# Seven products instead of eight in the output projection and the first MLP product, in one stream of 36 weight groups

### What is the reference?

```python
h = rms_norm(x, norm1_g);  proj = h @ w_in
q, k, v, qi, ki, wi, p_rw, ga, gb = split_cols(proj, IN_SPLITS)
att = dsa_attention(q, qi, wi * 8 ** -0.5, k_all, v_all, ki_all, ...)   # top-k, softmax
z_a = att @ w_att_out
rw, wkv_T = rwkv7_mix(p_rw, ...);  z_b = rw @ w_rw_out
mixed = sigmoid(ga) * z_a + sigmoid(gb) * z_b
x = x + mixed @ w_out                                # 640 x 1024 by 1024 x 1024
h2 = rms_norm(x, norm2_g)
x = x + square(relu(h2 @ w_ff1)) @ w_ff2             # 1024 x 4096, then 4096 x 1024
y = rms_norm(x, norm_f_g)
```

### What does the change do?

The output projection (4 groups), the first MLP product (16 groups) and the second (16 groups) become one stream of 36 groups of seven Strassen products, and the first MLP product is finished before the second begins. The products come in another order: A11, S1, S2, A12, S3, S4, A22, in three PSUM banks per group, the banks of two tiles taken in turn. The sums S1 and S2 lie in PSUM, S3 and S4 in SBUF; all blocks that the sums read lie in SBUF. VectorE makes the low parts of products 1 and 2 of each group but the first, GpSimd those of the other five. The normalised activations and hidden values are turned into seven operands in stretches of 4 x 320 elements, at the places in the stream that the tables name. Half of the residual goes to DRAM and back. In the first MLP product the result of a product is copied by ScalarE or added by VectorE to SBUF. Before the change a statistic took four matmuls, now two. The core of the diff, with the removed lines (shown above as they were) left out at the "...":

```diff
+FF1, FF2, END = 4, 20, 36
+PAIRS = FF2 - FF1
 A11, A12, A21, A22, S1, S2, S3, S4 = range(8)
...
+FACTOR = (A11, S1, S2, A12, S3, S4, A22)
+BANK = (0, 1, 0, 2, 0, 1, 0)
+FIRST = (True, True, False, True, False, False, False)
+N_B11, N_T1, N_T2, N_B21, N_T3, N_B22, N_T4 = range(7)
+RAW_SLOT = {A11: 2, A12: 1, A21: 3, A22: 0}
+def product(G, n):
+    return PRODUCTS * G + n
+def block_row(G, r):
+    if G < FF1:
+        return U_OUT + 2 * (G + 4 * (r // 2)) + r % 2
+    if G < FF2:
+        i = G - FF1
+        t = 8 * (i // 4) + i % 4 + 4 * (r // 2)
+        return U_FF + FF_UNITS * (t // FF_HALF) + 2 * (t % FF_HALF) + r % 2
+    quarter, g = divmod(G - FF2, 4)
     return U_FF + FF_UNITS * (quarter // 2) + 2 * FF_HALF + 4 * (2 * g + r // 2) + 2 * (quarter % 2) + r % 2
...
+SUM_AT = {(16, 6): (0, N_T1), (17, 6): (0, N_T3), (19, 0): (0, N_T2), (19, 1): (0, N_T4),
+          (21, 0): (1, N_T1), (21, 3): (1, N_T3), (22, 0): (1, N_T2), (22, 3): (1, N_T4),
+          (25, 3): (2, N_T1), (25, 6): (2, N_T3), (26, 3): (2, N_T2), (26, 6): (2, N_T4),
+          (29, 0): (3, N_T1), (29, 3): (3, N_T3), (30, 0): (3, N_T2), (30, 3): (3, N_T4)}
+HIGH_AT = ({(19, n): (0, n) for n in range(PRODUCTS)} | {(23, n): (1, n) for n in range(PRODUCTS)}
+           | {(25, 0): (2, N_B21), (25, 1): (2, N_B22), (26, 0): (2, N_T3), (27, 0): (2, N_B11), (27, 1): (2, N_T1),
+              (27, 2): (2, N_T2), (27, 3): (2, N_T4)}
+           | {(29, 0): (3, N_B11), (29, 1): (3, N_B21), (29, 2): (3, N_B22), (29, 4): (3, N_T1), (29, 6): (3, N_T3),
+              (30, 4): (3, N_T2), (30, 6): (3, N_T4)})
+REST_AT = {(19, 2): (0, N_B11), (19, 3): (0, N_T1), (19, 6): (0, N_T2), (20, 0): (0, N_T3), (20, 1): (0, N_T4),
+           (23, 1): (1, N_B11), (23, 3): (1, N_T1), (23, 6): (1, N_T2), (24, 0): (1, N_T3), (24, 1): (1, N_T4),
+           (27, 1): (2, N_B11), (27, 3): (2, N_T1), (27, 6): (2, N_T2), (28, 0): (2, N_T3), (28, 1): (2, N_T4),
+           (29, 6): (3, N_B11), (30, 6): (3, N_T1), (31, 0): (3, N_T2), (31, 3): (3, N_T3), (31, 6): (3, N_T4)}
+POOL_REST_AT = {(20, 0): (0, N_B21), (20, 4): (0, N_B22), (24, 0): (1, N_B21), (24, 4): (1, N_B22),
+                (27, 4): (2, N_B21), (27, 6): (2, N_B22), (31, 0): (3, N_B21), (31, 4): (3, N_B22)}
+SUMS_H, SUMS_F, PARTS_H, PARTS_F = 16, 32, 24, 52
...
+    raw_at = ((56, 61, 66, 71), (116, 121, 126, 131), (140.25, 173, 178, 183), (188, 193, 163, 168))
+    sum_at = ((51, 76, 81), (100, 105, 110)) * 2
+    high_at = ([16 + 5 * n for n in range(PRODUCTS)],) * 2 + ((16, 21, 26, 56, 61, 66, 71), (116, 121, 126, 131, 31, 36, 41))
...
+        def factor(G, a):
+            if a == A22 and G % 2 == 0:
+                return a22_even[:]
+            if a < RAWS:
+                return w_raw[:, RAW_SLOT[a], :]
+            if a in (S1, S2) and G == 0:
+                return first_sum[:, a - S1, :]
+            return {S1: acc[:, 1, 512:1024], S2: wk[:, 3, :], S3: w_sum[:, 0, :], S4: w_sum[:, 1, :]}[a]
+        def summed(G, a):
+            return 4 * G + {S1: 1, S3: 2, S2: 3, S4: 4}[a]
+        def bank(G, n):
+            if G % 2:
+                return wk[:, n, 0:HT]
+            return acc[:, n // 2, n % 2 * 512:n % 2 * 512 + HT]
...
+            def product_rest(G, n):
+                hi, lo = product_halves(product(G, n))
+                pool.wait_ge(p_high, product(G, n) + 1)
+                nc.gpsimd.tensor_tensor(lo, factor(G, FACTOR[n]), hi.bitcast(F32), ALU.subtract).then_inc(pool_low, 1)
+            def hidden_rest(quarter, n):
+                pool.wait_ge(op_high, PARTS_F + turn_in(HIGH_AT, quarter, n))
+                pool.wait_ge(op_summed, SUMS_F + 4 * quarter + 4)
+                nc.gpsimd.tensor_tensor(hid_lo[quarter][n][:], hid_raw[quarter][n][:], hid_hi[quarter][n][:].bitcast(F32),
+                                        ALU.subtract).then_inc(hid_rest_p, 1)
+            for G in range(END):
+                for n in pool_order(G):
+                    product_rest(G, n)
+                    if (G, n) in POOL_REST_AT:
+                        hidden_rest(*POOL_REST_AT[G, n])
...
+            def bank_wait(G, n):
                 if n == 0:
...
+                    if G < 2:
+                        pe.wait_ge(branch_read, 2 * (KD - 1 + G) + SEED)
+                    elif FF1 <= G - 2 < FF2:
+                        pe.wait_ge(act_read, 4 * (G - 2 - FF1) + 4)
+                        pe.wait_ge(dve_read, 3 * (G - 2 - FF1) + 3)
                     else:
...
+                        pe.wait_ge(out_read, added(G - 2) + 7)
+                if G == FF1 + 2 and n == 3:
+                    pe.wait_ge(rms_read, 3)
+                if FF1 <= G < FF2:
+                    if n in (2, 4, 5):
+                        pe.wait_ge(act_read, 4 * (G - FF1) + {2: 1, 4: 3, 5: 2}[n])
+                    elif n == 6:
+                        pe.wait_ge(dve_read, 3 * (G - FF1) + 2)
+                elif n in (2, 4, 5, 6):
+                    pe.wait_ge(out_read, added(G) + {2: 1, 4: 3, 5: 2, 6: 5}[n])
+            def multiply(G, n):
+                hi, lo = product_halves(product(G, n))
+                bank_wait(G, n)
+                if G and n in (1, 2):
+                    pe.wait_ge(dve_low, dve_count(G, n))
+                else:
+                    pe.wait_ge(pool_low, pool_count(G, n))
+                for b in range(4):
+                    operand_wait(G, n, b)
+                    x_hi, x_lo = halves_of(G, n, b)
+                    for m, (w_, x_) in enumerate(((hi, x_hi), (hi, x_lo), (lo, x_hi))):
+                        done = mm(bank(G, BANK[n]), w_[:, b * P:(b + 1) * P], x_, start=FIRST[n] and b == 0 and m == 0,
+                                  stop=b == 3 and m == 2, skip_group_check=True)
                 done.then_inc(p_used, 1)
...
+            for G in range(END):
+                for n in range(PRODUCTS):
+                    multiply(G, n)
+                if G == FF1 + 1:
+                    pe.wait_ge(sum_set, 2 * (KD - 1))
+                    pe.wait_ge(dve_read, 4)
                     for half in range(2):
...
+                        done = mm(bank(half, 2), mean_d, x_sum2[:, TOKENS[half]], start=True, stop=True)
+                    done.then_inc(sq_used, 1)
...
+            def product_high(G, n):
+                k, a = product(G, n), FACTOR[n]
+                if k >= SLOTS:
+                    act.wait_ge(p_used, k - SLOTS + 1)
+                elif product_slot(k) < 2:
+                    act.wait_ge(w_used, U_OUT - 1 + product_slot(k))
+                if a < RAWS:
+                    act.wait_ge(block_in[a], 16 * (G + 2))
+                else:
+                    act.wait_ge(w_summed, summed(G, a))
+                high(product_halves(k)[0], factor(G, a), p_high)
...
+            for G in range(END):
+                for n in range(PRODUCTS):
+                    act.wait_ge(p_used, product(G, n) + 1)
+                    if FF1 <= G < FF2 and n in (0, 1, 2, 6):
+                        hidden_copy(G, n)
+                    if product(G, n) + SLOTS < product(END, 0):
+                        product_high(*divmod(product(G, n) + SLOTS, PRODUCTS))
+                    h_after(G, n)
+                    if G == FF1 and 1 <= n <= 4:
+                        x1_square(n - 1)
+                    if G == FF1 + 1 and n < 4:
+                        x1_square(n + 4)
+                    if G == FF1 + 2 and n == 0:
+                        act.wait_ge(sq_used, 2)
+                        for half in range(2):
+                            A(rstd2[:, TOKENS[half]], bank(half, 2), ACT.Abs_reciprocal_sqrt, bias=eps_c[:, 0:1]).then_inc(rms_root, 1)
+                    if G in SCALE_AT and n == 1:
+                        hidden_square(SCALE_AT[G], ((0, N_B11), (1, N_T3)))
+                    if G in SCALE_AT and n == 3:
+                        hidden_square(SCALE_AT[G], ((2, N_B21), (3, N_B22)))
+                    if (G, n) in HIGH_AT:
+                        hidden_high(*HIGH_AT[G, n])
...
+            def block_sum(G, a):
+                x, y, op = {S1: (A21, A22, ALU.add), S2: (S1, A11, ALU.subtract), S3: (A11, A21, ALU.subtract),
+                            S4: (A12, S2, ALU.subtract)}[a]
+                for r in (x, y):
+                    if r < RAWS:
+                        dve.wait_ge(block_in[r], 16 * (G + 2))
+                    else:
+                        dve.wait_ge(w_summed, summed(G, r))
+                if a == S2:
+                    dve.wait_ge(w_summed, summed(G, S3))
+                if G and a in (S3, S4):
+                    dve.wait_ge(pool_low, pool_count(G - 1, FACTOR.index(a)))
+                V.tensor_tensor(factor(G, a), factor(G, x), factor(G, y), op).then_inc(w_summed, 1)
+            def product_rest(G, n):
+                hi, lo = product_halves(product(G, n))
+                dve.wait_ge(p_high, product(G, n) + 1)
```

(122 more changed lines are left out.)

628 lines of the change are left out of this document (332 added, 296 removed).

### What does the profiler show before the change?

The page is one execution under the profiler, slowest core; times in us unless marked ns, Lnnn a source line. Parts: engine busy times, 40 slices in busy tenths (PEclk is TensorE's granted clock), DMA queues, the critical chain, the costliest instruction groups (busy, mean ns, idle before and its releaser), DMA issues.

```text
span 1108.7 us, 23843 instructions
## 1 busy us (share of the span) xinstructions
PE 1079.5 (97%) x9693; PEld 1013.1 (91%) x9693; DVE 705.1 (64%) x1211; ACT 393.6 (36%) x754; POOL 633.7 (57%) x687
## 2 busy tenths in 40 slices
PE   9999999999899999999999999999999999999995
PEld 7977999988788888878899999999999999999995
DVE  7973787975766786772255335675477457745786
ACT  6342334533334333333411123332244124313453
POOL 7832466651322366433366665678578767866783
PEclk9999999999999999999999999999999999999998
DMA  7453542310101412222142223221331133203122
GB/s 256 103 88 54 94 112 71 111 46 3 41 4 44 145 51 56 77 77 77 49 153 76 76 77 105 76 87 57 104 87 57 58 114 94 77 30 114 48 77 95
DMA packets 48209, 89.29 MB, mean 81 GB/s; under 512 B 6600, under 2 KB 11088, under 8 KB 47920
## 3 DMA queue, kind: packets, MB, share of 16 engines
q1 hardware_dynamic: 43504, 77.88, 23.1%
q10 hardware_dynamic: 4608, 10.04, 4.5%
HBM read 80.06 MB, written 7.83 MB: 79 GB/s over the span
## 4 chain that ended last, share of the span: by engine, by line
PE 75%; DVE 18%; ACT 2%; issue 2%; POOL 1%; DMA 1%; SPq 0%; DVEq 0%; ACTq 0%; POOLq 0%
PE acc L797 20%; PE acc L798 13%; PE acc L1452 7%; PE wk L1452 7%; PE wk L797 6%; PE wk L798 4%; PE wk L957 3%; DVE hid_lo L2495 2%; DVE score L2136 1%; DVE max L2130 1%; PE acc L1007 1%; DVE invs L2278 1%; PE acc L1032 1%; DVE xT L2073 1%; PE wk L1336 1%
## 5 line engine op out<-in xcount | busy, mean ns | idle before, releaser
L683 POOL TENSOR_TENSOR w_lo<-w_raw,w_hi 128x512 fp32r<-128x512 f32 x178 | 246.3, 1384 | 14.8
L680 POOL TENSOR_TENSOR w_hi<-w_raw,ones_w 128x32 fp32r<-128x32 f32 x178 | 58.2, 327 | 324.7 <-PE acc L798 252.7
L797 PE MATMUL acc<-h_hi,w_hi 128*128 128x384 f32 x420 | 149.7, 357 | 1.1 <-ACT gt L1815 0.6
L797 PE MATMUL acc<-h_lo,w_hi 128*128 128x384 f32 x420 | 142.3, 339 | 0.0
L797 PE MATMUL acc<-h_hi,w_lo 128*128 128x384 f32 x420 | 142.3, 339 | 0.0
L681 POOL TENSOR_SCALAR w_hi<-w_raw 128x480 fp32r<-128x480 f32 x178 | 122.7, 689 | 0.1
L798 PE MATMUL acc<-h_hi,w_hi 128*128 128x256 f32 x420 | 117.8, 280 | 0.0
L798 PE MATMUL acc<-h_lo,w_hi 128*128 128x256 f32 x420 | 117.7, 280 | 0.0
L798 PE MATMUL acc<-h_hi,w_lo 128*128 128x256 f32 x420 | 117.6, 280 | 0.0
L797 PEld LDWEIGHTS acc<-h_hi,w_hi 128*128 128x128 f32 x420 | 79.3, 189 | 8.9 <-issue 4.8
L761 POOL TENSOR_TENSOR p_lo<-w_sum,p_hi 128x512 fp32r<-128x512 f32 x44 | 66.4, 1513 | 29.1 <-ACT p_hi L1982 29.1
(11 more groups left out here) (464 smaller groups left out, 3119.1 us busy)
## 6 DMA issues: line engine op xcount, KB each, us to landing
w_raw<-w SPq DMA_DIRECT2D x178, 256.0 KB, 2.6
w_block<-w SPq DMA_DIRECT2D x64, 256.0 KB, 2.9
line_scratch<-line ACTq DMA_DIRECT2D x8, 384.0 KB
xT<-xT SPq DMA_DIRECT2D x4, 640.0 KB, 6.6
x<-xT ACTq DMA_DIRECT2D x1, 2560.0 KB, 8.8
bias_p<-line_scratch SPq DMA_DIRECT2D x8, 256.0 KB, 4.4
kc<-k_cache SPq DMA_DIRECT2D x8, 256.0 KB, 2.6
vc<-v_cache SPq DMA_DIRECT2D x8, 256.0 KB, 2.6
```

Of the source, the lines that this page charges most:

```text
L680: nc.gpsimd.tensor_tensor(hi[:, s, 0:LEAD], w_raw[:, r, 0:LEAD], ones_w[:], ALU.mult).then_inc(w_high, 1)
L683: nc.gpsimd.tensor_tensor(lo[:, s, :], w_raw[:, r, :], hi[:, s, :].bitcast(F32), ALU.subtract).then_inc(w_split, 1)
L797: mm(out[:, 0:CUT], w_, x_[:, k0 + b, 0:CUT], start=go, stop=end)
```

### What were the times without the change?

| what | value |
|---|---|
| time, median of 3 | 1110.12 us |
| profiled execution, its span | 1108.7 us |
| PE busy | 1079.5 us (97%) |
| DVE busy | 705.1 us (64%) |
| POOL busy | 633.7 us (57%) |
| ACT busy | 393.6 us (36%) |
| first and last Strassen matmul start | 724.8 us, 1093.5 us |

### What was predicted before the run?

The prediction took TensorE, by its count of matmuls, to bound the changed stretches: 1110.1 - 34.8 (240 matmuls) - 1 (RMS statistic) + 8 (VectorE stalls) = 1082 us, range 1073 to 1096 us.

### What happened to the run time?

The edit cost 3.8% of the run time.

The kernel with the change takes 1151.4 us (median of 4, 1149.3 to 1153.3), the kernel before beside it 1109.7 us: a ratio of 1.038 (95% interval 1.036 to 1.039). It is 41.7 us slower where 28 us less were predicted. The profiled execution has a span of 1147.5 us (before: 1108.7 us).

The account below looks back on a forecast made before the run.

Parts of the forecast that it names:

- the time that the removed matmuls alone would give: Time before, 1110.1 us, less 34.8 us for 240 matmuls and under 1 us for the RMS statistic, without VectorE's allowance.
- TensorE bounds this part: In the stretches shown, TensorE is busy every microsecond, with a matmul of 320 columns per 0.145 us in the Strassen groups.
- time goes by the count of matmuls: Where the change acts, Strassen and plain matmuls cost about the same (0.145 and 0.144 us), so only their number counts.
- 240 fewer are worth about 35 us: Four output groups and sixteen of the first MLP product fall from 96 to 84 matmuls each: 240 x 0.145 = 34.8 us.
- the risk: VectorE may give time back: slightly over its budget per group, its late PSUM reads can stall TensorE.
- I allow 8 us for this: Loss for VectorE operations stalling TensorE in some twelve groups, at the entrance to the output product: 8 us added.
- nothing for the first MLP product: In the first MLP product's sixteen groups no loss from VectorE stalling TensorE was allowed.
- About 13 us, slightly over: VectorE's load per 12.2 us group in the second MLP product: 8.6 us plus 4.5 us for 1280-element operations.
- The prices in the sum: VectorE per group: 2 x 1.2 + 4 x 0.7 + 7 x 0.48 = 8.6 us, plus 4.5 us in the second MLP product.
- about 2 us: Price of each 1280-element VectorE operation in the second MLP product, up to nine in four groups, 4.5 us a group.
- 1.2 us: Price of a VectorE weight sum over 512 elements, both inputs in SBUF, beside a busy GpSimd; two per group.
- strongest way to the other side: VectorE operations all at the contended rate, sixteen groups at 15.1 us rather than 12.2: 46 us back, 1120 us; slower got 0.04.

### Why was the prediction wrong?

**The main cause of the 41.7 us.** The stream moves work onto VectorE in forms that read both inputs from SBUF, while GpSimd reads SBUF too for its low parts; such a VectorE instruction stands until GpSimd's current one is done (with GpSimd's instruction of 512, 256 and 128 columns, VectorE's 320-element scaling waited 996, 542 and 262 ns at the median). Additions out of PSUM queue behind it, and TensorE, which reuses a bank two products later, waits. With GpSimd's five weight low parts per group turned into fills with zeros (memsets, which read nothing), and VectorE's program untouched, the kernel took 1093.3 us instead of 1151.4 us. That is 58 of the about 77 us by which it missed the time that the removed matmuls alone would give (1074 us). With the two hidden low parts that GpSimd makes per quarter turned as well, the third weight sum taken from PSUM and two additions moved ahead at the entrance, it took 1083.6 us. By contrast, with 64 of VectorE's instructions cut to a fortieth of their length and GpSimd's reads left, it took 1143.5 us: the load on VectorE alone is not the cause.

The Trainium skill, "SBUF — State Buffer", section "Who interferes with whom", says that a VectorE instruction with two SBUF inputs contends with a GpSimd instruction that reads SBUF, not with one that only writes, and that this contention is an exclusive lock. The traces agree: 1484 ns beside reading and 683 ns beside writing for the same sum of 512 elements.

**What was right.** TensorE bounds this part, time goes by the count of matmuls, and 240 fewer are worth about 35 us: in the first MLP product the matmuls kept their 0.145 us, and with GpSimd's reads away the kernel came within 9 us of the sum. VectorE was also named as the risk, with the right form (a bank must be read within one product).

**The step that failed: "I allow 8 us for this".** The 8 us stood for an overloaded VectorE in some twelve groups and at the entrance to the output projection, with nothing for the first MLP product. The term was mis-sized by nearly a factor of ten: it was 77 us. TensorE was idle for 19 us up to the end of the output projection, for 11 us in the first MLP product and for 28 us in the second, and about 20 us went to slower matmuls.

- *Average load was used where order decides.* "About 13 us, slightly over" for a group of 12.2 us was turned into a small loss. But additions that free a bank share one queue with instructions of up to 4.2 us: in one case two scalings and a low part of 1280 elements took 6.8 us, 2.5 us of it their own work, and TensorE stood for 7.1 us. In the second MLP product TensorE was idle for 28 us.
- *The scalings of hidden values were left out of the load.* The prices in the sum were near: the 36 instructions of 1280 elements took 2.05 us on average ("about 2 us"), and the two sums with both inputs in SBUF 1.28 us (1.2 us), though one of them took 1.48 us. But the 64 scalings (two SBUF inputs, 1.22 us each, 74.7 us in all) are not in it. Sixteen of them fell in four of the most loaded groups, 5 us a group. With the scalings cut to 8 of 320 columns the kernel was 8 us faster, and with them moved off VectorE in a later version 9 us, so this is some 8 or 9 of the 77 us.
- *The output projection was not summed at all.* The prediction said only that something is lost "at the entrance". There seven operands of the normalised activations are made per group (four differences, seven low parts, 0.72 to 0.96 us each by the groups of the changed kernel from 610 to 710 us), on top of sums, additions and the merge. VectorE was busy for 24.5 of 25 us, and of TensorE's 19 us 9.1 us were one wait while VectorE finished the last merge.
- *The first MLP product was put at nothing.* It lost 5 us in its first four groups, while VectorE also made the root-mean-square statistic. In its last group TensorE waited 5.7 us for one addition to the hidden values, which stood behind a 1280-element low part of 3.8 us made for the second product.
- *Matmuls after a wait ran slower, and this was no term of the sum.* After the 7.1 us wait the next twelve matmuls started 0.27 us apart, those later 0.146 us. From 600 to 1133 us TensorE was busy for 475.6 us with 3084 recorded matmuls; at 0.146 us each these are 450 us, so about 25 us went there, against 5 us in the kernel before (3344 in 493.4 us). This is an estimate, as records can be missing; with GpSimd's five low parts turned into memsets the busy time of this part fell by 17 us, which is near.

The prediction's own strongest way to the other side (all VectorE instructions at the contended rate, 1120 us) had the mechanism right and got 4% of chance. It priced the second MLP product alone and left the slower matmuls out; so it too fell 31 us short.

**Stays open.** Nobody has shown that this stream can beat the kernel before. The fastest version that computes everything took 1113.8 us: GpSimd's low parts in quarters up to the second MLP product, the third sum from PSUM, scaling moved to the end, two additions ahead. Beside it the kernel before was 0.3% faster. What the remaining 39 us to 1074 us consist of was read from traces (waits of about 30 us there), not tried away. Interleaving the two MLP products, so that the slack of VectorE in the first (busy for 5 to 7 of 12.25 us in that version) meets the load of the second, was not tried.

### What carries over to other kernels?

Before moving work to VectorE, count its instructions by where their inputs lie: beside a GpSimd that reads SBUF, one with two SBUF inputs cost its own time plus a wait of up to about one GpSimd instruction (0.48 became 1.48 us at the median here, beside GpSimd instructions of 1.5 to 1.7 us), one with an input in PSUM its own (0.69 us either way). A sum can often be rewritten to take its second operand from PSUM, and a factor that commutes with the next steps can be moved to where it is applied once. Read a long mean against the least duration of the same group: VectorE's busy time includes such waits. Sum every stage, the entrance too, and when an engine comes to 100% of the budget do not price that as a small loss: whatever frees a bank waits behind its longest instruction.

### What did the runs show of the hardware that I had not expected?

- The wait is a hand-over at instruction ends, not a shared rate: with GpSimd's instruction of 512, 256 and 128 columns the median wait of a 320-element scaling was 996, 542 and 262 ns. Beside memsets it was nothing at the median, whether one of 0.53 us or eight of 0.15 us, and with no GpSimd instruction in the stream that reads, none of the 64 scalings took over 489 ns.
- It holds both ways: GpSimd's low part of 512 columns took 1.30 us where VectorE read PSUM (983.48 us in the changed kernel) and again at 998.68 us, but 1.5 to 2.1 us on average over the groups of the stream, in which VectorE's reads of SBUF fall.
- GpSimd's instructions have a price each: 1.0 us for 256 columns and 0.6 us for 128 beside VectorE, so quarters of a low part cost it 2.4 us instead of 1.6 us, and TensorE's waits for it grew from 4.8 to 14.2 us.
- TensorE was at the lower of its two levels after the long waits of this kernel: from 1013.75 us, after 7.1 us idle, 320 columns took 0.267 us (1.2 GHz, a granted clock of 0.50) until about 1017.1 us, and 0.146 us after (1.00). The same pitch of 0.27 us followed waits of 5.7 us (891 us) and 4.4 us (1032 us). Inside the first MLP product, without waits, the granted clock is 1.00.
